# Causal masks on one key block at a time, with running sums still on pairs of key blocks

**Profile.** The page is one execution under the profiler, slowest core; times in us unless marked ns, Lnnn a source line. Parts: engine busy times, 40 slices in busy tenths (PEclk is TensorE's granted clock), DMA queues, the critical chain, the costliest instruction groups (busy, mean ns, idle before and its releaser), DMA issues.

```text
span 1004.3 us, 20408 instructions; the slowest of 8 cores (999.7 to 1004.3 us)
## 1 busy us (share of the span) xinstructions
PE 857.3 (85%) x5145; PEld 456.6 (45%) x5228; DVE 765.6 (76%) x978; ACT 731.8 (73%) x1380; POOL 244.0 (24%) x283
## 2 busy tenths in 40 slices
PE   1779887989968788987887999899999999999857
PEld 1335443636745556654543444444444444444423
DVE  2857786765676887887787999986777688999955
ACT  3375858567457678778888898877776779899745
POOL 3000000000154765456443312330000300321300
PEclk9779998999977999999999999999999999999979
DMA  9963030007063524420085000000311322000002
GB/s 210 191 134 86 1 86 1 1 1 127 14 114 59 111 44 82 78 55 2 2 143 142 1 1 1 2 1 1 134 46 74 127 94 64 1 1 2 1 1 84
DMA packets 16525, 58.26 MB, mean 58 GB/s; under 512 B 2464, under 2 KB 2592, under 8 KB 13472
## 3 DMA queue, kind: packets, MB, share of 16 engines
q0 software_dynamic: 5328, 29.13, 16.8%
q1 hardware_dynamic: 11088, 27.83, 8.6%
HBM read 77.70 MB, written 8.39 MB: 86 GB/s over the span
## 4 chain that ended last, share of the span: by engine, by line
PE 47%; DVE 23%; issue 12%; ACT 12%; POOL 2%; DMA 1%; DVEq 1%; SPq 1%; ACTq 1%; POOLq 0%; another core or an unknown queue 0%
DVE racc L1294 15%; PE bk L842 8%; ACT pt L1244 6%; PE bk L1031 5%; PE bk L1057 5%; PE bk L989 4%; PE bk L853 4%; PE bk L991 4%; PE bk L947 4%; PE bk L1002 3%; PE bk L948 2%; POOL pt L1583 2%; PE bk L1007 1%; PE bk L1068 1%; PE bk L879 1%
## 5 line engine op out<-in xcount | busy, mean ns | idle before, releaser
L1244 ACT ACTIVATE pt<-bk,rstdk 128x512 bf16<-128x512 f32 (+3 forms) x640 | 365.7, 625 | 50.3 <-PE bk L991 26.0
L1294 DVE TENSOR_TENSOR racc<-racc,pt 128x1024 f32<-128x1024 f32 (+3 forms) x304 | 352.1, 1158 | 53.2 <-POOL pt L1583 17.7
L989 PE MATMUL bk<-QpT,KcT 128*128 128x512 bf16 (+3 forms) x618 | 213.8, 349 | 12.8 <-ACT pt L1244 9.7
L991 PE MATMUL bk<-QrT,KrT 128*128 128x512 bf16 (+3 forms) x632 | 218.3, 349 | 3.9 <-ACT pt L1244 2.5
L1002 PE MATMUL bk<-pt,Vp 128*128 128x512 bf16 (+3 forms) x620 | 186.2, 347 | 19.0 <-POOL pt L1583 17.3
L1583 POOL TENSOR_TENSOR pt<-pt,maskb 128x256 bf16<-128x256 bf16 x128 | 138.1, 1096 | 228.2 <-ACT pt L1244 228.0
L989 PEld LDWEIGHTS bk<-QpT,KcT 128*128 128x128 bf16 x640 | 62.5, 98 | 95.9 <-issue 55.5
L1002 PEld LDWEIGHTS bk<-pt,Vp 128*128 128x128 bf16 x640 | 61.3, 98 | 85.1 <-issue 30.0
L947 PE MATMUL bk<-w_kv,xk 128*128 128x192 bf16 x512 | 80.4, 253 | 6.1 <-ACT cst L1195 3.0
L991 PEld LDWEIGHTS bk<-QrT,KrT 128*128 128x128 bf16 x640 | 62.7, 98 | 43.0 <-issue 1.3
L948 PE MATMUL bk<-xk 128*128 128x128 bf16 x512 | 78.9, 225 | 0.0
(11 more groups left out here) (182 smaller groups left out, 1394.4 us busy)
## 6 DMA issues: line engine op xcount, KB each, us to landing
xk<-x_kvT POOLq DMA_DIRECT2D x16, 1024.0 KB, 8.7
xo<-x_ownT SPq DMA_DIRECT2D x32, 260.0 KB, 6.4
outT<-outst SPq DMA_DIRECT2D x32, 256.0 KB, 2.0
x<-x_resT SPq DMA_DIRECT2D x3, 2048.0 KB, 9.9
s_w_o<-w_o POOLq DMA_DIRECT2D x1, 2048.0 KB, 16.6
s_w_plg<-w_plg POOLq DMA_DIRECT2D x1, 2048.0 KB, 28.4
x1z<-x_resT SPq DMA_DIRECT2D x1, 1536.0 KB, 6.7
posq_i<-pos_own SPq DMA_DIRECT2D x1, 1024.0 KB, 12.0
```

The costliest lines, as they stand in the source:

```text
L989: pe.matmul(ps[:, c0:512], lhsT=KcT[:, kb * 128:(kb + 1) * 128], rhs=QpT[a][:, h, c0:512], start=True, stop=False)
L991: pe.matmul(ps[:, c0:512], lhsT=KrT[:, kb * 128:(kb + 1) * 128], rhs=QrT[a][:, h, c0:512], start=False, stop=True).then_inc(*sig("s", a, b))
L1244: act.activation(out=pt[:, b % NPT, c0:512], in_=bank("S", a, b)[:, c0:512], func=AF.Exp, scale=rstdk[:, kb, h:h + 1], bias=0.0).then_inc( ...
L1294: return dve.tensor_tensor(out=out_, in0=a, in1=b, op=op)
```

**Starting point.**

- median of 3 runs: 1022.75 us (1009.16 to 1093.31)
- profiled execution, device time: 1006.17 us
- its span, slowest of 8 cores: 1004.3 us (999.7 to 1004.3)
- PE busy: 857.3 us (85%)
- DVE busy: 765.6 us (76%)
- ACT busy: 731.8 us (73%)
- POOL busy: 244.0 us (24%)
- masks (POOL, `pt<-pt,maskb`, x128): 138.1 us, 1096 ns each

**Computes.**

```
s = jnp.einsum('bqhd,bkhd->bhqk', qb, k, preferred_element_type=jnp.float32) * scale
mask = k_pos[None, :] <= q_pos[:, None]
s = jnp.where(mask[None, None], s, NEG_INF)
pr = jax.nn.softmax(s, axis=-1).astype(v.dtype)
return jnp.einsum('bhqk,bkhd->bqhd', pr, v)
```

**Modification.** A mask instruction covers one key block instead of two, so there are 256 of 128 columns instead of 128 of 256. A "v" waits for the mask of its own key block, and the sums of a pair wait for the mask of its second block. The scheduler is told 0.63 instead of 0.75 for a mask, and its dependences are changed in the same way.

```diff
-        "s": [{}], "e": [{}], "k": [{POOL: 0.75}], "v": [{}], "r": [{}]}
+        "s": [{}], "e": [{}], "k": [{POOL: 0.63}], "v": [{}], "r": [{}]}
...
     elif kind == "k":
-        after((("e", m, b + 1), 0))
+        after((("e", m, b), 0))
     elif kind == "v":
-        after((("k", m, b - b % 2) if block_of(m, b) >= 16 * m else ("e", m, b), 0))
+        after((("k", m, b) if block_of(m, b) >= 16 * m else ("e", m, b), 0))
     elif kind == "r":
-        after((("k", m, b) if block_of(m, b) >= 16 * m else ("e", m, b + 1), 0))
+        after((("k" if block_of(m, b) >= 16 * m else "e", m, b + 1), 0))
...
-                 Flow([("k", m, it) for m, it in tiles if block_of(m, it) >= 16 * m and it % 2 == 0], 1),
+                 Flow([("k", m, it) for m, it in tiles if block_of(m, it) >= 16 * m], 1),
...
                 if kb >= 16 * a:
-                    pe.wait_ge(*on("pm", a, b - b % 2))
+                    pe.wait_ge(*on("pm", a, b))
...
                 if kb >= 16 * a:
-                    dve.wait_ge(*on("pm", a, b))
+                    dve.wait_ge(*on("pm", a, b + 1))
...
-                pool.wait_ge(*on("pt", a, b + 1))
-                edge = pt[:, b % NPT:b % NPT + 2, c0:c0 + 128]
-                mask = (c0 // 128 % 2) * 4 + r % 4
-                tt(edge, edge, maskb[:, mask:mask + 2, :], ALU.mult).then_inc(*sig("pm", a, b))
+                pool.wait_ge(*on("pt", a, b))
+                edge = pt[:, b % NPT, c0:c0 + 128]
+                tt(edge, edge, maskb[:, (c0 // 128 % 2) * 4 + r % 4, :], ALU.mult).then_inc(*sig("pm", a, b))
```

**Estimate beforehand.** The prediction took nearly saturated GpSimd to bound the masked stretches: 30 us of added mask time, less some hidden in the first two windows and freed matmul waits, gave 23 us net on 1006.2, so 1029 us, 8 in 10 between 1004 and 1060.

**Outcome.** Change in run time: +0.82%.

The kernel after took 1018.98 us (median of 12, 1014.56 to 1062.84), the kernel before beside it 1022.89; the ratio is 1.0082, 95% interval 1.0054 to 1.0110, so the change made it 0.8% slower. Executions in which a die ran long at a lower clock are left out of every ratio, and most of before's were, which is why its median stands above. The profiled execution took 1016.42 us, where that of before took 1006.17.

What follows compares the result with a forecast made beforehand.

Steps and rivals of the forecast that it cites:

- within 2%: Whole kernel: the time after the change lies within 2% of before; chance 0.35.
- slower by over 2%: Whole kernel: the change makes it slower by over 2%; chance 0.55, the likeliest of three cases.
- GpSimd is all but full where masks are applied: Last 16 key blocks of each head and window: eight pair masks take 10.1 us of GpSimd work in 10.5 us.
- a half mask costs more than half of a pair: GpSimd's masks: two halves at 0.447 us are 0.89 us, 0.24 more than a pair at 0.657.
- 1.9 us of fixed cost: Each stretch of eight pairs: splitting adds 1.9 us of GpSimd instruction cost, 30 us over the 16 stretches.
- an excess over the masks' best time that stays at 4.8 us: Each stretch: masks exceed their best time by 4.8 us with VectorE working beside them, taken as unchanged by splitting.
- The rival that doubled the excess: If excess comes per instruction, a stretch needs 16.8 us of GpSimd and the kernel passes 1055 us; no separate chance given.
- the 447 that was taken from another operation: Half mask's assumed best time: 0.447 us, taken from the 128-column operation on krd.
- little of this can be made up later: Masked stretches: sums still wait for both halves and exponentials for the sums, so little added mask time is recovered.
- 1.9 us per stretch and 23 us net: Masked stretches: 1.9 us added to each, 30 us over 16, leaving 23 us net on the profiled 1006.2 us.
- most of it did hide, as predicted: First two windows: GpSimd has idle time there, so some of the 30 us of added mask time hides.
- a few us from matmuls that no longer wait for the partner's mask: TensorE: earlier release of a first key block gives a few us back, part of 17.3 us lost to masks.

**Why the prediction was right in its direction and too large.**

**The main cause of the outcome.** The change made the kernel 0.8% slower (ratio 1.0082), and all of it was lost in the first two windows, while the keys are made, for the most part in the new order into which the scheduler, told another price and other dependences, put the program. With the halves, and the order made for them, in the first two windows only, the kernel took 1016.64 us against 1008.72 (ratio 1.0083); with them in the last two only, 1009.38 (1.0001).

The new order begins most groups of keys earlier among the pieces of the attention (the ninth of sixteen after 32 exponentials instead of 50, at 353.5 us instead of 370.6 on core 2). TensorE then idles as long as before in these windows (35.9 us and 36.8), but runs longer at 1.2 GHz (27.3 us and 10.2 on that core), and its matmuls take 214.1 us instead of 206.2. That is the loss: 17.1 us more at half speed can add up to 8.5 us of matmul time (an estimate, half of it), and 7.9 came. Core 3 of the same program had 17.1 us more still (44.4) and took 6.7 us more. The price isn't the same everywhere: in a run whose first two windows were those of before, 17.1 us at 1.2 GHz instead of 10.2 cost nothing (243.2 us and 243.1).

The mask instructions' own time is the smaller part: with half masks in the old order these windows took 245.8 us in the median, against 243.1 before and 250.9 in the change. Pair masks put into the new order took 263.8 us there, but TensorE then waited 19.9 us for masks instead of 5.2, so that run doesn't price the order by itself.

**Right in direction, in part by luck.** The measured time lies in the stated range, at "within 2%", which had a chance of 0.35, where "slower by over 2%" had 0.55. Half masks alone do slow the kernel, as predicted, and mostly in the last two windows. But in the change those windows showed no loss (409.7 us, and 410.5 before), and the loss that was measured came from a stage and a cause that the prediction doesn't name.

**Right: GpSimd is all but full where masks are applied, and a half mask costs more than half of a pair.** The prediction put the sixteen half masks of a stretch (the last 16 key blocks of a head and window) at 12.0 us of GpSimd time, from 10.1: 1.9 us of fixed cost, and an excess over the masks' best time that stays at 4.8 us. With half masks in the old order they came to 12.6 to 12.9 us in the third window, without gaps, and the sums waited for masks. The fixed cost was smaller than predicted (sixteen at 417 ns best are 1.3 us more than eight at 667), and the excess grew, from about 4.7 to 6.0 us. The rival that doubled the excess, 16.8 us, is far off. Half masks take 415 ns at best, near the 447 that was taken from another operation.

**Wrong in size: "little of this can be made up later", 1.9 us per stretch and 23 us net.** Half masks alone, every engine's order kept, cost 10.6 us (1018.99 against 1008.39). On a core whose clock held, the last two windows grew from 410.5 to 416.8 us, 0.8 us for each of their eight stretches; the first two grew by 2.7 us in the median, so there most of it did hide, as predicted. Two terms were left out of the sum: the first half mask starts 0.65 us earlier, since it doesn't wait for the second exponential, and VectorE's adds get shorter beside shorter masks (971 to 760 ns at 512 columns). No run separates the two. The adds and the masks held each other up before: a 1024-column add of before took 1.24 us without a mask beside it and 1.51 beside masks (core 0, 895.6 and 898.3 us). The Trainium skill's page "SBUF — State Buffer", section "SBUF: two separate sides", says that VectorE with two SBUF inputs and a GpSimd operation that reads SBUF take a shared pair of ports exclusively, for a whole instruction. The adds here lost 211 to 213 ns at 768 and 512 columns while the masks' best time fell by 243 ns (660 to 417), which fits that.

**Missed: the change is also a new program order.** The prediction summed instructions as if they kept their places. The scheduler decides greedily, and with another price and other dependences the order differs from the fourth group of keys on. In the last two windows the new order is the better one: with the old pair masks in it they took 406.6 us, 3.9 less than before, which covers what the half masks cost there. Another price for the mask, 0.375 instead of 0.63, gave a third order and 1052.65 us.

**The early release gave TensorE nothing back.** The prediction counted on a few us from matmuls that no longer wait for the partner's mask. TensorE's waits for masks rose, from 17.3 us to 22.2.

**Left open.** What in the new order makes the clock fall more often isn't settled. In after, core 2 fell to 1.2 GHz six times in the first two windows (three times in before), the last two at 457.9 and 495.4 us; in the stretch before each of these TensorE was idle for about a third, but so it was in a stretch of before at 450 us that no fall followed, and before the fall at 396.5 us it was idle for 1.08 of 6.8 us only. No run kept the new order and filled TensorE's gaps. Three stretches of after:

```profile
389.70:396.50 6.80, 5.72 (x55) 3.50 (x53) 6.09 (x10) 5.59 (x15) 6.48 (x12) 1.00 0.74 135
451.10:457.90 6.80, 4.60 (x43) 2.54 (x42) 4.97 (x11) 4.83 (x14) 5.23 (x9) 1.00 0.01 4
488.60:495.40 6.80, 4.39 (x27) 1.84 (x26) 4.85 (x4) 3.74 (x10) 6.80 (x13) 1.00 0.88 170
```

and that of before:

```profile
450.00:456.80 6.80, 4.57 (x25) 1.84 (x23) 3.81 (x8) 6.76 (x12) 4.33 (x6) 1.00 0.01 2
```

The columns are stretch and length, PE, PEld, DVE, ACT and POOL busy us, granted clock, DMA share and GB/s.

**What to carry to other kernels.**

Where a scheduler lays out the program, a change to one step's price or dependence is two changes: measure the new instruction in the old order, and the change in one stage at a time, and cut the runs by stage before naming a cause. The old instruction in the new order says less where that order was made for waits that the old instruction doesn't have. A longer engine time in a saturated stretch is not its price on the path: ask what the shorter pieces release earlier, and which neighbour they hold up for less. Where a stage is longer and TensorE's idle time is not, look at its granted clock.

**What the runs showed of the hardware.**

- The same idle time went with very different clocks: in the first two windows 36.8, 35.9 and 36.1 us idle went with 10.2, 27.3 and 44.4 us at 1.2 GHz (core 2 of before, cores 2 and 3 of after). The last two are one program, and the spans of these cores lie 8.5 us apart.
- Splitting a mask made its GpSimd time grow by 30% (138.1 to 179.2 us) and took 20.2 us off VectorE's adds (352.1 to 331.9), though VectorE's own instructions were the same.
